# First attention: scores on four strips of 32 queries, rows of 512 columns in place of 768

## The diff under test

The 128 queries of a unit are four strips of 32. The queries of strip c are the tokens 128c to 128c + 127 of one residue class, so their near keys lie in the 256 keys that begin at 128 max(0, c - 1). Each strip's near scores are a matmul of 32 queries on those 256 keys, written to 32 partitions of PSUM; the far scores are cut into the same strips with all 128 keys. A score row is then 256 near and 256 far columns. The distance table follows, the row operations are 512 wide, four blocks are transposed instead of six, and one bank takes the turned blocks. ScalarE's one copy of near blocks becomes three.

```diff
--- before.py
+++ after.py
@@ -527,7 +527,8 @@
             WID = PADS + S
             ubuf = [arena[:, 56 * S + b * WID:56 * S + (b + 1) * WID] for b in range(2)]
             sbuf = [arena[:, 56 * S + 2 * WID:56 * S + 3 * WID], arena[:, 76 * S:76 * S + WID]]
-            dist0 = arena[:, 76 * S:76 * S + S + 3]
+            NEAR = 2 * P
+            dist0 = arena[:, 76 * S:76 * S + NEAR + 3]
             dist12 = arena[:, 76 * S + S + 4:76 * S + S + 260]
             x_got = [sem(f"x_got{k}") for k in range(KT)]
             con_got, par_got = sem("con_got"), sem("par_got")
@@ -773,7 +774,7 @@
             def mod_row_at(g):
 
                 return tiles(67 if g < 3 else 19, 1)[:, 0]
-            score = [arena[:, 71 * S + b * 768:71 * S + (b + 1) * 768] for b in range(3)]
+            score = [tiles(71 + b, 1)[:, 0] for b in range(3)]
 
             def near_t(p, off):
 
@@ -802,7 +803,7 @@
             def qk_out(n, g):
 
                 if g == 0:
-                    return psum[:, 2 if n % 2 == 0 else 4]
+                    return psum[:, 2 if n % 2 == 0 else 4, 0:NEAR]
                 return psum[:, 3 if n % 2 == 0 else 0, (g - 1) * P:g * P]
 
             def filler(n):
@@ -848,11 +849,15 @@
                         for b in (0, 2, 3, 4, 5, 6, 7):
                             bank_take(pe, b)
                     same = slice(r * P, (r + 1) * P)
-                    nc.tensor.matmul(qk_out(n, 0), qk_tile(p % 2, 0)[rows, same], qk_tile(p % 2, 3)[rows],
-                                     start=True, stop=True)
+                    strips = [slice(32 * c, 32 * c + 32) for c in range(4)]
+                    for c, to in enumerate(strips):
+                        k0 = P * max(0, c - 1)
+                        nc.tensor.matmul(qk_out(n, 0)[to], qk_tile(p % 2, 0)[rows, same][:, to],
+                                         qk_tile(p % 2, 3)[rows, k0:k0 + NEAR], start=True, stop=True)
                     for g in (1, 2):
-                        last = nc.tensor.matmul(qk_out(n, g), qk_tile(p % 2, g)[others, same],
-                                                qk_tile(p % 2, 3 + g)[others, same], start=True, stop=True)
+                        for to in strips:
+                            last = nc.tensor.matmul(qk_out(n, g)[to], qk_tile(p % 2, g)[others, same][:, to],
+                                                    qk_tile(p % 2, 3 + g)[others, same], start=True, stop=True)
                     last.then_inc(qk_done, 1)
 
                 def output_begin(m):
@@ -880,8 +885,8 @@
                     if n - 1 in mod_steps:
                         g = mod_steps[n - 1]
                         mod_turn_in(pe, g, mod_row_at(g), mod_area, m3_row_in, m3_turned)
-                    for c in range(6):
-                        last = nc.tensor.transpose(psum[:, 5 + c // 4, (c % 4) * P:(c % 4 + 1) * P],
+                    for c, to in enumerate((1, 0, 2, 3)):
+                        last = nc.tensor.transpose(psum[:, 5, to * P:(to + 1) * P],
                                                    score[n % 3][:, c * P:(c + 1) * P], ident)
                     last.then_inc(tr_done, 1)
                     if n + 2 < NU:
@@ -927,11 +932,11 @@
 
                     def slope(g):
                         return ccol("neg_slope_1", g * NH + head)
-                    nc.vector.scalar_tensor_tensor(sc[:, 0:S], dist0[:, 3 - r:3 - r + S], slope(0),
+                    nc.vector.scalar_tensor_tensor(sc[:, 0:NEAR], dist0[:, 3 - r:3 - r + NEAR], slope(0),
                                                    qk_out(n, 0), ALU.mult, ALU.add)
                     for g in (1, 2):
                         last = nc.vector.scalar_tensor_tensor(
-                            sc[:, S + (g - 1) * P:S + g * P], dist12[:, (g - 1) * P:g * P], slope(g),
+                            sc[:, NEAR + (g - 1) * P:NEAR + g * P], dist12[:, (g - 1) * P:g * P], slope(g),
                             qk_out(n, g), ALU.mult, ALU.add)
                     last.then_inc(qk_free, 1)
                     dve.drain()
@@ -1000,10 +1005,13 @@
                         act.wait_ge(pv_done, 4 * p)
                     elif n >= 4:
                         act.wait_ge(pv_done, n // 2 - 1)
-                    turned = psum[:, 5:7].rearrange("p a n -> p (a n)")
-                    nc.scalar.activation(near_t(p, off)[:, :, r], turned[:, 0:640].rearrange("p (c w) -> p c w", w=160)[:, :, 0:64],
-                                         ACT.Copy)
-                    nc.scalar.activation(far_t(n), turned[:, S:S + 256], ACT.Copy)
+                    turned = psum[:, 5]
+                    nc.scalar.activation(near_t(p, off)[:, 0, r], turned[:, P:P + 64], ACT.Copy)
+                    for half in range(2):
+                        nc.scalar.activation(near_t(p, off)[:, 1:4 - half, r, 32 * half:32 * half + 32],
+                                             turned[:, 32 + 160 * half:P + 128 * half].rearrange(
+                                                 "p (c w) -> p c w", w=32), ACT.Copy)
+                    nc.scalar.activation(far_t(n), turned[:, NEAR:NEAR + 256], ACT.Copy)
                     if n - 1 in mod_steps:
                         g = mod_steps[n - 1]
                         nc.scalar.activation(mod3[:, 4 * g:4 * g + 4, :], mod_area.rearrange(
@@ -3337,7 +3345,7 @@
         np.broadcast_to(fix.reshape(-1), (P, 64)), np.eye(P), np.full((P, P), 1 / D),
         np.full((P, P), 1 / P), np.full((P, 1), EPS), np.full((P, 1), LN_EPS),
         (p % 32)[:, None] == np.arange(2)], axis=1)
-    d = 4 * p[:, None] + 3 - np.arange(S + 3)[None, :]
+    d = 4 * (p[:, None] % 32) + 3 + P * (p[:, None] >= 32) - np.arange(2 * P + 3)[None, :]
     dist0 = np.where((d >= 0) & (d <= 128), d, MASKED)
     d = p[:, None] - p[None, :]
     dist12 = np.concatenate([np.where(d >= 0, 4 * d, MASKED),
```

## What the kernel has to compute

```python
ATTN_PAIRS = ((128, 1), (512, 4), (2048, 16))   # (window, dilation)
...
scores = jnp.einsum('bnqrhd,bnkrhd->bnrhqk', qb, kk) * (HEAD_DIM ** -0.5)
...
valid = (rel >= 0)[None] & (rel <= win_sub)[None] & (key_pos >= 0)
bias = -slopes[:, None, None] * (dilation * rel).astype(jnp.float32)[None]
scores = jnp.where(valid[None, :, None, None], scores + bias[None, None, None], NEG_INF)
lse = jax.nn.logsumexp(scores, axis=-1)
p = jnp.exp(scores - lse[..., None])
out = jnp.einsum('bnrhqk,bnkrhd->bnqrhd', p, vv)
...
wts = jax.nn.softmax(jnp.stack(lses, axis=0), axis=0)
merged = jnp.sum(wts[..., None] * jnp.stack(outs, axis=0), axis=0)
```

## Baseline

| | |
|---|---|
| median of three runs | 3259.0 us (3258.58 to 3260.05) |
| span of the profiled execution | 3263.3 us |
| TensorE matmul busy | 3163.4 us (97%) |
| TensorE weight load busy | 2468.3 us (76%) |
| VectorE busy | 1637.6 us (50%) |
| ScalarE busy | 1051.9 us (32%) |
| GpSimd busy | 1575.7 us (48%) |
| granted TensorE clock | 9 tenths or more in all 40 slices |
| scores of the first attention (line 854) | 508.3 to 983.3 us |

### Its profile

One profiled execution on the slowest core, in us unless ns is written; L12 is line 12 of the kernel. 1 busy time (PEld: TensorE's weight loads), 2 busy tenths in 40 slices (PEclk: granted clock), 3 DMA queues, 4 the chain that ended last, 5 costly groups with the idle time before them and its releaser, 6 DMA issues. The chain is left out here.

```text
span 3263.3 us, 40931 instructions
## 1 busy us (share of the span) xinstructions
PE 3163.4 (97%) x15066; PEld 2468.3 (76%) x15066; DVE 1637.6 (50%) x2750; ACT 1051.9 (32%) x2027; POOL 1575.7 (48%) x891
## 2 busy tenths in 40 slices
PE   8999999999999999999999999999998999999998
PEld 7887897777765877777778777776666876878886
DVE  4761103443444044545521344638888897657731
ACT  2110203333334144444430223646666201321111
POOL 6665564344332534434467765720002464656664
PEclk9999999999999999999999999999999999999999
DMA  4233222322234322222346543322212221222221
GB/s 163 97 102 116 104 97 68 107 91 89 106 110 168 102 96 78 100 94 84 101 165 219 181 149 115 104 84 75 78 67 78 75 93 65 91 78 97 97 97 58
DMA packets 97688, 337.84 MB, mean 104 GB/s; under 512 B 10737, under 2 KB 12785, under 8 KB 97362
## 3 DMA queue, kind: packets, MB, share of 16 engines
q1 hardware_dynamic: 89568, 319.77, 28.4%
q10 hardware_dynamic: 7234, 12.98, 1.2%
q0 software_dynamic: 688, 2.49, 0.3%
HBM read 310.03 MB, written 22.54 MB: 102 GB/s over the span
## 5 line engine op out<-in xcount | busy, mean ns | idle before, releaser
L298 PE MATMUL psum<-arena_r,arena_r 128*128 128x512 f32 (+1 forms) x3096 | 1221.4, 395 | 26.1 <-DVE arena_r L609 8.4
L300 PE MATMUL psum<-arena_r,ring_r 128*128 128x512 f32 (+1 forms) x3216 | 1246.6, 388 | 0.0
L288 POOL TENSOR_SCALAR arena_r<-ring 128x1024 fp32r<-128x1024 f32 x431 | 462.7, 1073 | 1579.1 <-PE psum L300 1064.2
L299 PE MATMUL psum<-arena_r,arena_r 128*128 128x512 f32 (+1 forms) x3096 | 1197.7, 387 | 0.0
L290 POOL TENSOR_TENSOR ring_r<-ring,arena_r 128x1024 fp32r<-128x1024 f32 x431 | 1060.7, 2461 | 75.8 <-issue 43.4
L298 PEld LDWEIGHTS psum<-arena_r,arena_r 128*128 128x128 f32 x3096 | 585.1, 189 | 180.4 <-issue 50.8
L300 PEld LDWEIGHTS psum<-arena_r,ring_r 128*128 128x128 f32 x3216 | 609.0, 189 | 124.8
L299 PEld LDWEIGHTS psum<-arena_r,arena_r 128*128 128x128 f32 x3096 | 585.1, 189 | 117.3 <-issue 4.4
L930 DVE SCALAR_TENSOR_TENSOR arena<-arena,con,psum 128x512 f32<-128x512 f32 x64 | 47.9, 748 | 405.5 <-PE psum L854 405.5
L2883 DVE SCALAR_TENSOR_TENSOR psum<-arena,par,psum 128x512 f32<-128x512 f32 x215 | 152.0, 752 | 9.3 <-issue 0.5
L1484 DVE SCALAR_TENSOR_TENSOR arena<-arena,con,psum 128x128 f32<-128x128 f32 (+1 forms) x64 | 35.0, 548 | 227.3 <-PE psum L1334 227.3
(11 more groups left out here) (421 smaller groups left out, 4118.3 us busy)
## 6 DMA issues: line engine op xcount, KB each, us to landing
ring<-in_weights SPq DMA_DIRECT2D x535, 512.0 KB, 3.3
ring_r<-half_store SPq DMA_DIRECT2D x32, 512.0 KB, 3.3
half_store<-arena_r SPq DMA_DIRECT2D x16, 512.0 KB, 4.7
half_store<-ring_r SPq DMA_DIRECT2D x16, 512.0 KB, 5.2
gate_store<-arena ACTq DMA_DIRECT2D x14, 256.0 KB, 3.9
arena<-in_x_t SPq DMA_DIRECT2D x8, 256.0 KB, 4.9
arena<-arena ACTq DMA_DIRECT2D x16, 128.0 KB, 3.5
arena<-gate_store ACTq DMA_DIRECT2D x1, 2048.0 KB, 9.8
```

The source lines that it names most:

```text
L288: nc.gpsimd.tensor_scalar(hi_part(t), src, 1.0, 1.0, ALU.mult, ALU.mult)
L298: nc.tensor.matmul(out, w_hi, a_hi, start=start, stop=False)
L299: nc.tensor.matmul(out, w_hi, a_lo, start=False, stop=False)
L300: return nc.tensor.matmul(out, w_lo, a_hi, start=False, stop=stop)
```

## On the chip

Change in run time: -1.6%.

The changed kernel takes 3207.95 us (median of four runs, 3206.46 to 3217.16) beside 3259.53 us before: a ratio of 0.9844, with a 95% interval of 0.9831 to 0.9857, so 51.6 us less.

The account below looks back on a forecast made before the run. The prediction took TensorE's own row of work in the first attention as the bound. Transposes 16 us plus scores 10 us made 26 us saved, so 3259 becomes 3233 us, range 3208 to 3258.

Parts of the forecast that it names:

- What bounds the stage: First attention, 508 to 983 us: TensorE sets the pace; VectorE's score instructions waited 405.5 us for its scores.
- The transposes: First attention, 64 units: two fewer transposes at 0.125 us each give back 0.25 us a unit, 16 us in all.
- The scores: First attention: 24 short passes on eight array parts take 0.9 us instead of 1.05, saving 10 us in all.
- full overlap: Score passes on eight truly parallel parts: about 0.52 us a block, 34 us saved; with transposes 50 us, giving 3209 us.
- The narrower rows: First attention, VectorE and ScalarE: savings on the 768-wide reduction, exponential and scaling are mostly off the path; no term.
- The strongest way to end slower: Score passes spaced by starts at 0.08 us: 24 take 1.92 us, plus 40 us, 3299 us; chance of slower 0.09.
- The lower end of the range: Whole kernel: 3208 us, beside the 3209 us forecast if the score passes overlap fully.

## Afterwards

### Why the prediction was right in its direction and too small in its size

The main cause of the measured 51.6 us is that TensorE, whose row of work paces the first attention, does a unit's scores in 0.60 us in place of 1.05: its cut matmuls work side by side on eight parts of the array, and the near ones pass 256 columns in place of 512. Over 64 units that is some 29 us; two transposes fewer a unit give 14 us, and shorter waits for the row work and a steadier clock the rest. The scores' part needs both halves of the edit: with the strips alone, on all 512 keys, the block took 0.99 us and the kernel 3256.5 us; with the near strips on 256 keys but the far scores uncut it took 1.2 us and the kernel 3251.4 us, against 3261.8 us for the kernel before on that chip.

- What bounds the stage: forecast as TensorE's own sequence of work. Held. Two of the four transposes done a second time, read by nobody, cost 15 us; rows made 768 columns wide again, about 47 us of VectorE's time, cost the kernel 9 us.
- The transposes: forecast at 0.125 us each and 16 us in all. The two that went measured 0.11 us each, 14 us in all, and two repeated ones cost 15 us.
- The scores: forecast at 0.9 us a block, 0.15 us saved, 10 us in all. This is the step that failed. The mechanism, parts of the array side by side, was right; the spacing of the passes was mis-sized. It was taken as 0.04 us, half of what eight passes of 128 columns on two halves of the array seemed to take in the kernel before. But those eight were limited by their columns and not by their starts, as the rows below this list show, so they gave only an upper bound of what a start costs. In the changed kernel 24 passes went through in 0.60 us, 0.025 us each, and the block came near the 0.52 us that full overlap was priced at. The term is 29 us where the sum had 10, which is 19 of the 25 us by which the forecast of 3233 us is too long.
- The narrower rows: forecast as mostly off the path and put at nothing. Making them wide again cost 9 us, more or less 6 by the two intervals, and the account of starts has 6 us outside the scores and the transposes. They count at the start of the stage and where a unit has no weight tile of the next pair, and TensorE waits for the chain through VectorE and ScalarE: its waits there fell from 8.0 to 3.0 us, and with the wide rows put back they were 10.1 us. That term was left out of the sum, and so was the clock, which was at its lower level for 6.5 us of the stage in the profiled execution of before, costing some 3 us, and at its full level throughout in that of the changed kernel.
- The strongest way to end slower, passes spaced by their starts at 0.08 us: refuted. 24 passes took 0.60 us and not 1.92, and on one strip the second near pass came 0.24 us after the first at 256 columns and 0.45 us at 512.
- The lower end of the range, 3208 us, on which the measured 3207.95 us nearly falls, came from the price of full overlap, 50 us for scores and transposes. That the total agrees is partly luck: scores and transposes gave 43.6 us, and terms that the sum did not have gave the rest.

The eight passes in the kernel before, and the piece behind them:

```profile
633.57 0.66 PE L903 MATMUL psum<-arena 128*64 128x128 f32 x8
634.05 1.68 PE L911 MATMUL psum<-arena 128*64 128x256 f32 x16
```

The 0.66 us that the forecast divided by eight is a duration, which in the records overlaps the next piece. From start to start the eight hold TensorE for 0.48 us: four passes on each half, 0.12 us each, as long as one transpose of 128 columns (0.11 to 0.125 us).

What was not foreseen is how much hangs on cutting the far scores too. They gain no columns by it, and before the change they ran beside the near ones on the other 64 rows for nothing; yet left whole beside narrow strips they come after them, and 42 us of the gain goes. The Trainium skill, TensorEngine Tiling (Array Packing), section Key Properties, says that changing the tiling mode, and not just the tile, drains TensorE, and that different tiles can load weights and multiply in parallel. The traces agree: with unlike cuts the far groups started 0.56 us after the near ones, with like cuts 0.03 us after.

How the gain splits is read from sums of starts in two profiled executions, 29.5 + 14.1 + 6.4 us, 50.0 of the 51.6 us; where the last microsecond or two lie stays open. That the steadier clock comes from the shorter wait ahead of it is not shown by a run of its own.

### What to carry to other kernels

When TensorE is the path, price a group of small matmuls by the part of the array that is held longest: columns of its passes, with parts that lie side by side counted once. Cut everything in the group alike, also what has nothing to save, since unlike cuts are done one after the other (1.20 us against 0.60 us here). Read how long a piece holds the engine from start to start, not from its duration. And where a trace gives the spacing of instructions that were limited by something else, take it as an upper bound of their start cost, and let the range reach to the case in which starts cost nothing.

### What the runs showed of the hardware that was not expected

The scaling of the 512-wide rows on VectorE is slower on average, 709 ns, than that of 768-wide rows in the kernel before, 648 ns. Its least time is shorter, 0.49 us against 0.62; but the shorter units have moved it, in every second unit of most pairs, into the time in which GpSimd subtracts the halves of a weight tile. The timelines of VectorE and GpSimd in the changed kernel:

```profile
697.55 0.49 DVE L950 TENSOR_SCALAR arena<-arena,small 128x512 f32<-128x512 f32 x1
...
704.25 0.92 DVE L950 TENSOR_SCALAR arena<-arena,small 128x512 f32<-128x512 f32 x1
...
911.57 2.38 DVE L950 TENSOR_SCALAR arena<-arena,small 128x512 f32<-128x512 f32 x1
```

```profile
695.03 2.39 POOL L290 TENSOR_TENSOR ring_r<-ring,arena_r 128x1024 fp32r<-128x1024 f32 x1
...
702.48 2.41 POOL L290 TENSOR_TENSOR ring_r<-ring,arena_r 128x1024 fp32r<-128x1024 f32 x1
...
910.81 2.86 POOL L290 TENSOR_TENSOR ring_r<-ring,arena_r 128x1024 fp32r<-128x1024 f32 x1
```

The first scaling starts 0.13 us after GpSimd's subtraction has ended (695.03 + 2.39 = 697.42) and takes 0.49 us. The second starts inside one, which ends at 704.89, and it ends 0.28 us after that, at 705.17. The third starts 0.76 us into a subtraction, takes 2.38 us, and again ends 0.28 us after the subtraction (913.67, 913.95). So the scaling's end follows the subtraction's end however early it starts: it waits rather than sharing. The Trainium skill, SBUF — State Buffer, section "SBUF: two separate sides", calls the port pair that VectorE and GpSimd share an exclusive lock for the whole instruction; these rows agree. It costs the kernel next to nothing yet: TensorE's transposes waited 0.2 us in all for the scaling. In a stage paced by VectorE the same shift could eat what the narrower rows give; no run here shows that.

TensorE's clock went with its longest wait, early in the last pair, behind a unit without a weight tile. In the kernel before, with the strips alone and with the wide rows this wait was 3.1, 3.3 and 3.7 us, and in each some 6.5 us from about its end ran at a granted clock of 0.50 or 0.51. In the changed kernel it was 1.9 us, and the clock stayed at 1.00; with the far scores whole and with the transposes repeated it was 1.8 and 1.9 us, and some 3 us that began 2 to 3 us later ran at 0.50 or 0.51. That is no full account of the clock: behind a wait of 0.9 us in the middle of the stage it was at 0.50 or 0.51 for some 3 us with the far scores whole and with the wide rows, and not in the changed kernel, which had the same wait.
